# Sorted token numbers and gates by one-hot products in place of scatters, with the first gathers issued one stage earlier

## The chip, the cores and the metric

The kernel runs on the 8 cores of one Trainium2 chip. Each pair of cores has one of four sequences; a core owns 2048 of its 4096 tokens and needs nothing from the others after the start. The metric is the device time of the slowest core in microseconds (us). Engines are named PE (matrix products), DVE, ACT and POOL (elementwise work), SP (a queue that issues transfers). POOL also issues transfers: the indirect ones, whose rows are picked by a list of numbers.

## The reference, cut to what matters

A decoder layer: attention and a gated recurrence, an output projection with a residual and a layer norm, which gives `h`, and then a mixture of experts. Each token takes its best group out of 4 and, inside it, its best 2 of 4 experts:

```python
def hierarchical_moe(h, router_w1, router_b1, router_w2, router_b2, w_gate, w_up, w_down):
    ...
    p_group = softmax(xt @ router_w1 + router_b1)
    pg, gsel = lax.top_k(p_group, 1)
    ...
    pe, esel = lax.top_k(softmax(logits2, axis=-1), TOPK_IN_GROUP)
    weights = pg * (pe / jnp.sum(pe, axis=-1, keepdims=True))
    ...
    for e in range(N_EXPERTS):
        he = silu(xt @ w_gate[e]) * (xt @ w_up[e])
        y = y + gates[:, e:e + 1] * (he @ w_down[e])
```

The result is normalized again, `layer_norm(alpha * h + y)`.

## The kernel before, in words

The program has stages with a barrier between them: projections, scalars, rounds of attention and recurrence (`build_mix`), then `build_output` and `build_experts`. The change touches these two.

`build_output` runs over 16 tiles of 128 own tokens, written as a software pipeline in steps: each engine has its own loop, and an engine executes its instructions in the order written. For tile t PE makes the projection (`mix`, 16 products of yT and wout), DVE adds the residual that SP loads as `xt` (line 1585, key `res`) and takes statistics (`mv`), ACT normalizes (`nrm`, after the statistics of the next tile in its order), POOL multiplies by g and adds b (`h`), and SP stores the rows to `s_h` in DRAM. PE transposes them in float32 (`ht`), DVE and ACT copy the halves (`hT`), and PE makes the router's logits (`lg`, float32, weights `wr`, 20 columns).

SP's loop is one queue: at step t it waits for `h` of tile t-3, stores it to `s_h`, then loads `xt` of tile t and one piece of the first group's expert weights (`we`, 512 KB each).

After every fourth tile DVE runs `route(b)` (line 1518) for 512 tokens: the one-hot row of the best group (OH), the gates of the four experts of that group (GR, about half of the instructions), and from two small products of PE (`rank`: a strict triangle and a sum over the tiles before) the token's place within its group. POOL then scatters the token numbers, 4 bytes each, to these places in the DRAM list `s_id`, in four indirect transfers a batch (line 1669), which were issued one or two steps later behind `h` of a tile. SP stores the gates as rows of 16 floats to `s_g`.

At the end DVE works out from the groups' counts (`cnt`) how many tiles of 128 each group fills and which expert weights each of the NTILE = 19 tiles of the sorted list needs (`wu`). POOL waits for all scatters and gathers the sorted list as 19 rows of 128 numbers (`idt`, line 1677), PE transposes them, and DVE writes them as integers (`ids`). After the barrier `build_experts` starts.

`build_experts` runs over the 19 tiles with 4 experts each, 76 steps. POOL gathers the tile's rows X from `s_h` and the gates XG from `s_g` (lines 1889 and 1891), and the weights of each expert into `C.we` (line 1898); a weight row whose number is out of bounds is not moved, which is how a tile with the same group as the one before keeps its weights. PE makes the gate and up products (8 products of 512 columns), ACT the silu (`sg`), DVE `he` from it, the gate column of XG and the up half; PE transposes `he` and makes the down products. DVE, ACT and DVE normalize, and POOL scatters the rows to the output. X has 6 buffers, the weights one for each of the 4 experts: the load for the next tile waits until PE has read the expert's weights for this one (`d`).

Waits are semaphores: `Eng.wait_ge` holds a wait for the next instruction, `then` in DVE's code makes the next instruction wait for the last.

## Time and profile before

| what | value |
|---|---|
| runs | 1573.59, 1587.36, 1586.41 us; median 1586.41 |
| profiled execution | 1574.98 us |
| its slowest core, core 4 | span 1573.3 us, mean granted clock 0.890 |
| spans of cores 0 to 7 | 1555.8, 1573.2, 1561.6, 1541.1, 1573.3, 1545.9, 1572.6, 1562.6 us |
| busy, share of the span | PE 72%, DVE 58%, ACT 52%, POOL 48% |
| longest landing of an `xt` load, cores 0 to 7 | 26.1, 33.3, 39.6, 30.2, 28.8, 25.3, 35.3, 26.7 us |

The profile shows one execution on core 4. The span runs from the first to the last instruction; the execution's time is 1.7 us more. The granted clock is that of TensorE as a share of its upper level (2.4 GHz); 0.50 is its lower level (1.2 GHz). In the views a line such as L95 is that of a helper which records the operation (L95 a tensor-tensor operation, L103 one with a scalar, L86 a matrix product, L89 a transpose, L92 an activation, L106 a copy, L113 a plain transfer); the tiles' names tell the work apart (r before a name marks the router's small tiles, as in rL and rOH).

### The profile page before, as it was taken

Reading aid. Unit: us, or ns where it says so; the run is one execution under the profiler, and the core shown is the slowest. Engines: PE = TensorE matmul, PEld = TensorE weight load, DVE = VectorE, ACT = ScalarE, POOL = GpSimd, SP = SyncE. Lnnn points to the kernel's source line nnn. Section 1 sums busy time; section 2 is a strip of 40 time slices with the busy share of each in tenths; the row PEclk is TensorE's granted clock in tenths of the full one; section 3 lists DMA queues with packets and bytes.
Section 4 is the critical chain, followed back from the end, with each engine's and each line's share of the span. In section 5 each row is a group of like instructions: output and inputs, shape, how many; then the busy total and the mean of one; then the engine's idle time right before and its main releaser. Section 6 shows DMA issues by size and latency. Waiting matters only on the chain. (4 is left out here: it accounts for less than half of the span.)

```text
span 1573.3 us, 26289 instructions; the slowest of 8 cores (1541.1 to 1573.3 us)
## 1 busy us (share of the span) xinstructions
PE 1130.6 (72%) x9952; PEld 733.3 (47%) x9952; DVE 920.0 (58%) x1827; ACT 825.3 (52%) x1565; POOL 754.8 (48%) x844
## 2 busy tenths in 40 slices
PE   1889898898768787877887885861641486968685
PEld 0445444444356676776776772531341132423242
DVE  0788878888747677777777763343333143534244
ACT  0556656566557777777777872211110263636364
POOL 2555655555455656656656541642331352535252
PEclk9999999999879999999999997885855698979798
DMA  9964445453274544544654204656845125251510
GB/s 152 163 131 100 91 81 117 96 107 71 61 125 79 92 80 81 100 76 82 104 79 85 54 3 126 214 103 73 113 59 19 41 71 191 69 203 52 212 46 33
DMA packets 123070, 150.77 MB, mean 96 GB/s; under 512 B 62149, under 2 KB 96318, under 8 KB 121408
## 3 DMA queue, kind: packets, MB, share of 16 engines
q0 software_dynamic: 40224, 79.12, 25.3%
q1 hardware_dynamic: 82720, 69.97, 22.3%
q8 instruction: 79, 1.29, 0.4%
q14 instruction: 47, 0.39, 0.1%
HBM read 264.89 MB, written 58.50 MB: 206 GB/s over the span
## 5 line engine op out<-in xcount | busy, mean ns | idle before, releaser
L103 DVE SCALAR_TENSOR_TENSOR AC<-RAW,cw,AC 128x512 f32<-128x512 f32 (+1 forms) x288 | 251.9, 875 | 105.9 <-ACT RAW L92 88.9
L86 PE MATMUL ps<-yT,W 128*128 128x512 bf16 (+2 forms) x1280 | 242.6, 342 | 40.7 <-DMA W<-w_mix 38.3
L86 PE MATMUL ps<-we,xT 128*128 128x512 bf16 x608 | 159.6, 410 | 70.1 <-DMA we<-s_we,wu 61.5
L92 ACT ACTIVATE PT<-ps 128x512 bf16<-128x512 f32 x288 | 170.0, 596 | 53.9 <-PE ps L86 52.7
L86 PEld LDWEIGHTS ps<-yT,W 128*128 128x128 bf16 x1280 | 119.3, 99 | 125.8 <-DMA W<-w_mix 34.0
L1898 POOL DMA_INDIRECT we<-s_we,wu x76 | 81.9, 1078 | 164.3 <-PE ps L86 116.5
L86 PE MATMUL ps<-qT,kT 128*128 128x256 bf16 x576 | 144.9, 278 | 0.0
L106 DVE CAST B<-ps 128x512 bf16<-128x512 f32 x128 | 88.3, 690 | 80.3 <-PE ps L86 78.8
L86 PEld LDWEIGHTS ps<-we,xT 128*128 128x128 bf16 x608 | 58.3, 103 | 157.9 <-DMA we<-s_we,wu 83.2
L103 DVE SCALAR_TENSOR_TENSOR he<-sg,XG,ps 128x256 bf16<-128x256 f32 x76 | 36.0, 473 | 160.6 <-ACT sg L92 153.0
L86 PE MATMUL ps<-biasT,ident_bf 128*128 128x256 bf16 x512 | 129.4, 279 | 0.0
L86 PE MATMUL ps<-vaug,PT 128*128 128x129 bf16 x1152 | 115.5, 223 | 11.9 <-DVE ytk L95 7.9
L86 PE MATMUL ps<-W,yT 128*128 128x512 bf16 (+1 forms) x640 | 103.4, 307 | 0.0
L95 POOL TENSOR_TENSOR HR<-HR,g 128x1024 f32<-128x1024 f32 x16 | 37.6, 2351 | 133.7 <-ACT HR L92 133.7
L92 ACT ACTIVATE A<-ps 128x512 bf16<-128x512 f32 (+1 forms) x160 | 94.7, 592 | 5.4 <-PE ps L86 3.9
L103 DVE SCALAR_TENSOR_TENSOR HR<-xt,ps 128x512 f32<-128x512 f32 x32 | 20.7, 683 | 127.9 <-DMA xt<-x_own 106.8
L92 ACT ACT_TABLE_LOAD x42 | 53.9, 1283 | 75.4 <-PE ps L86 37.7
L95 POOL TENSOR_TENSOR Z<-ic,Bd 64x256 bf16<-64x256 bf16 x64 | 51.3, 801 | 80.4 <-DVE Boff L95 76.5
L92 ACT ACTIVATE sm<-mv,eps 128x1 f32<-128x1 f32 x16 | 4.7, 295 | 158.1 <-DVE sm L103 127.6
L92 ACT ACTIVATE AC<-ps,cw 128x512 f32<-128x512 f32 (+1 forms) x96 | 58.9, 614 | 54.0 <-PE ps L86 53.9
L86 PEld LDWEIGHTS ps<-vaug,PT 128*128 128x128 bf16 x1152 | 77.6, 99 | 15.6 <-issue 3.9
L86 PE MATMUL ps<-we,heT 128*128 128x512 bf16 x304 | 84.9, 406 | 0.0
(280 smaller groups left out, 2829.3 us busy)
## 6 DMA issues: line engine op xcount, KB each, us to landing
s_we<-w_e POOLq DMA_DIRECT2D x48, 512.0 KB, 6.1
yT<-xT POOLq DMA_DIRECT2D x8, 1024.0 KB, 14.2
Pbc<-s_P SPq DMA_DIRECT2D x32, 256.0 KB, 5.0
xt<-x_own SPq DMA_DIRECT2D x16, 512.0 KB, 8.4
s_h<-HR SPq DMA_DIRECT2D x16, 512.0 KB, 10.6
we<-s_we SPq DMA_DIRECT2D x12, 512.0 KB, 8.1
W<-w_mix POOLq DMA_DIRECT2D x4, 1280.0 KB, 48.4
s_k<-OUT SPq DMA_DIRECT2D x32, 128.0 KB, 2.8
```

Of the source, the lines that this page charges most:

```text
L86: return self.put(self.e.matmul(out, lhsT=lhsT, rhs=rhs, start=start, stop=stop, **k))
L92: return self.put(self.e.activation(out=out, in_=in_, func=func, **k))
L95: return self.put(self.e.tensor_tensor(out=out, in0=in0, in1=in1, op=op))
L103: return self.put(self.e.scalar_tensor_tensor(out=out, in0=in0, scalar=scalar, in1=in1, op0=op0, op1=op1))
L106: return self.put(self.e.tensor_copy(out=out, in_=in_))
L1898: ld_w[x].inc(e.indirect_dma_start(out=C.we[:, x, :], out_offset=None, in_=C.s_we, in_offset=bass.IndirectOffsetOnAxis(ap=C.wu[:, i, x:x + ...
```

## The change

Four things change.

1. The scatters to `s_id`, the gather `idt`, the fill of `s_id` at the start and the stores to `s_g` are gone. A token's place in its group is split on DVE into a multiple of 128 (KH) and a rest, and the rest becomes a one-hot row of 128 columns (LOH, float32, one for each of the 16 tiles). At the end three masks (MM: does this token's column of the sorted list equal column i; the same times the partition; the same times the tile) are multiplied on PE with LOH, 16 products summed in one bank, and give the sorted token numbers, with FAR for places that no token takes.
2. `route` is split in two: `places` (the place and LOH, which now waits for the rank products ahead of the gates) and `gates`. The last batch's gates come after `ids`.
3. The gates go the same way: GM is the mask times the gates, 16 more products with LOH sum to the sorted gates, and DVE copies them to `C.xg`, from which the expert stage reads its gate columns; the XG gathers are gone.
4. POOL gathers X of the first two tiles and the first tile's weights inside `build_output`, as soon as `ids` and `wu` stand and the last stores to `s_h` have landed, and not after the barrier.

```diff
             def places(b):
...
+                dve.wait_ge(products, 'rank', b)
+                then(dve.tt(RK[:], bank(7)[:, 0:16].rearrange("p (a b) -> p a b", a=4), OH, ALU.mult), 'RK', b)
+                PO = s4['pos'][:]
+                then(dve.put(e.tensor_reduce(out=PO, in_=RK[:], axis=AX.X, op=ALU.add)), 'pos', b)
+                then(dve.tt(ge[:], PO.unsqueeze(2).to_broadcast([128, 4, 16]), K[:, M_K:M_K + 16].unsqueeze(1).to_broadcast([128, 4, 16]), ALU.is_ge), 'ge', b)
+                then(dve.put(e.tensor_reduce(out=KH[:, 4 * b:4 * b + 4], in_=ge[:], axis=AX.X, op=ALU.add)), 'kh', b)
+                then(dve.stt(s4['lo'][:], KH[:, 4 * b:4 * b + 4], -128.0, PO, ALU.mult, ALU.add), 'lo', b)
+                vec.inc(dve.tt(LOH[:, 4 * b:4 * b + 4, :], s4['lo'][:].unsqueeze(2).to_broadcast([128, 4, 128]),
+                               K[:, M_R:M_R + 128].unsqueeze(1).to_broadcast([128, 4, 128]), ALU.is_equal), 'loh', b)
...
-                vec.inc(dve.tt(GR[:, 4 * b:4 * b + 4, 0:4], GT[:], w4(s4['den'][:]), ALU.mult), 'gates', b)
-                dve.wait_ge(products, 'rank', b)
-                then(dve.tt(RK[:], bank(7)[:, 0:16].rearrange("p (a b) -> p a b", a=4), K[:, M_GOFF:M_GOFF + 16].rearrange("p (a b) -> p a b", a=4), ALU.add), 'RK', b)
-                then(dve.tt(RK[:], RK[:], OH[:], ALU.mult), 'rk2', b)
-                then(dve.put(e.tensor_reduce(out=s4['pos'][:], in_=RK[:], axis=AX.X, op=ALU.add)), 'pos', b)
...
+                vec.inc(dve.tt(GR[:, 4 * b:4 * b + 4, :], GT[:], w4(s4['den'][:]), ALU.mult), 'gates', b)
...
+            then(dve.tt(MM[:, :, 0, :], t16(col[:]), k3(M_I, NTILE).unsqueeze(1).to_broadcast([128, N, NTILE]), ALU.is_equal), 'MM0')
+            vec.inc(dve.ts(MM[:, :, 1, :], MM[:, :, 0, :], P, ALU.mult), 'MM1')
+            vec.inc(dve.tt(MM[:, :, 2, :], MM[:, :, 0, :], t16(k3(M_I, N)), ALU.mult), 'MM')
...
+            vec.inc(dve.copy(C.ids[:], idv[:, 0, :]), 'ids')
+            gates(3)
+            dve.wait_ge(vec, 'gates', 3)
+            vec.inc(dve.tt(GM[:], MM[:, :, 0, :].unsqueeze(3).to_broadcast([128, N, NTILE, 4]), GR[:].unsqueeze(2).to_broadcast([128, N, NTILE, 4]), ALU.mult), 'GM')
+            dve.wait_ge(products, 'xg')
+            vec.inc(dve.copy(C.xg[:], bank(6)[:, 0:4 * NTILE]), 'xg')
...
-                t = step - 5
-                if 0 <= t < N and t % 4 == 3:
-                    b = t // 4
-                    pool.wait_ge(st_pad, 0)
-                    for j in range(4):
-                        pool.wait_ge(vec, 'posu', b)
-                        pool.flush()
-                        sc_i[b % 2].inc(e.indirect_dma_start(
-                            out=C.s_id, out_offset=bass.IndirectOffsetOnAxis(ap=posu[b % 2][:, j:j + 1], axis=0),
-                            in_=K[:, M_TID + 4 * b + j:M_TID + 4 * b + j + 1], in_offset=None, bounds_check=bound, oob_is_err=False), b, j)
...
+            for q in range(N - NHR, N):
+                pool.wait_ge(st_h[q % NHR], q)
+            pool.wait_ge(vec, 'wu')
+            pool.wait_ge(vec, 'ids')
+            pool.wait_ge(ld['we'], 11)
...
-                if q % 4 == 1 and q > 4:
-                    b = q // 4 - 1
-                    sp.wait_ge(vec, 'gates', b)
-                    st_g.inc(sp.dma(C.s_g[b * 512:(b + 1) * 512, :].rearrange("(t p) g -> p t g", p=128), GR[:, 4 * b:4 * b + 4, :]), b)
```

On POOL, the end of `build_output` and the start of `build_experts`. `HR` are the rows of a tile (`h`), the branches are the stage's end, and a count behind a row says how often it repeats. Before:

```order
L95 TENSOR_TENSOR HR<-HR,b 128x1024
L1669 DMA s_id<-moe,posu 8192x1 x8
L1677 DMA idt<-s_id,rowu 19x128
L1431 UNCONDITIONAL_BRANCH
L1878 UNCONDITIONAL_BRANCH
L1889 DMA X<-s_h,ids 128x1024
L1891 DMA XG<-s_g,ids 128x16
L1898 DMA we<-s_we,wu 128x6144 x4
L1889 DMA X<-s_h,ids 128x1024
```

and after:

```order
L95 TENSOR_TENSOR HR<-HR,b 128x1024
L1688 DMA X<-s_h,ids 128x1024
L1692 DMA we<-s_we,wu 128x6144 x4
L1688 DMA X<-s_h,ids 128x1024
L1428 UNCONDITIONAL_BRANCH
```

The six gathers move from behind the stage's end to ahead of it, and the last two batches' scatters and the list's gather are gone.

On SP, around the first routing of `build_output`: the store of tile 5's rows and the load of tile 8's `xt`. Before:

```order
L113 DMA s_h<-HR 128x1024
L113 DMA s_g<-GR 128x4x16
L113 DMA xt<-x_own 128x1024
L113 DMA we<-s_we 128x2048
L113 DMA s_h<-HR 128x1024
```

and after:

```order
L113 DMA s_h<-HR 128x1024
L113 DMA xt<-x_own 128x1024
L113 DMA we<-s_we 128x2048
L113 DMA s_h<-HR 128x1024
L113 DMA xt<-x_own 128x1024
```

The `s_g` store, which waited for the batch's gates, no longer stands ahead of the `xt` load.

On PE, the end of `build_output`, from the last logits. Before:

```order
L86 MATMUL ps<-wr,h32T 128x20 x16
L86 MATMUL ps<-rOHb,rtri 128x16
L86 MATMUL ps<-rPRE,rones 128x16
L86 MATMUL ps<-rPRE,rones 128x4
L89 MATMUL ps<-ident_f,idt 128x19
L1431 UNCONDITIONAL_BRANCH
```

and after:

```order
L86 MATMUL ps<-wr,h32T 128x20 x16
L86 MATMUL ps<-rPRE,rones 128x4
L86 MATMUL ps<-rOHb,rtri 128x16
L86 MATMUL ps<-rPRE,rones 128x16
L86 MATMUL ps<-rMM,rLOH 128x57 x16
L86 MATMUL ps<-GM,rLOH 128x76 x16
L1428 UNCONDITIONAL_BRANCH
```

The counts' product moves ahead of the rank products, and two groups of 16 float32 products take the place of the transpose.

## Rows read from the trace of the kernel before

**Rows 1.** The table by stretches of core 4: each engine's busy time, clock, DMA.

```profile
955.00:1190.00 235.00, 125.17 (x646) 84.26 (x646) 85.11 (x220) 36.56 (x71) 87.76 (x46) 0.70 0.65 117
...
1190.00:1243.00 53.00, 2.58 (x16) 1.65 (x17) 16.98 (x77) 4.74 (x6) 13.14 (x13) 0.50 0.21 26
```

**Rows 2.** The list of waits, 955 to 1230: total us, times, longest.

```profile
DVE HR L103 <- DMA xt<-x_own: 106.8, 12, 29.8
```

**Rows 3.** DVE's instructions in order of time: start, length, idle time before.

```profile
1007.53 1.29 DVE L103 SCALAR_TENSOR_TENSOR HR<-xt,ps 128x512 f32<-128x512 f32 x2 [6.35 <-DMA xt<-x_own]
...
1021.81 1.28 DVE L103 SCALAR_TENSOR_TENSOR HR<-xt,ps 128x512 f32<-128x512 f32 x2 [3.85 <-DMA xt<-x_own]
...
1035.93 0.17 DVE L106 CAST posu<-rpos 128x4 uint32<-128x4 f32 x1
...
1041.38 1.28 DVE L103 SCALAR_TENSOR_TENSOR HR<-xt,ps 128x512 f32<-128x512 f32 x2 [5.28 <-DMA xt<-x_own]
...
1078.67 1.28 DVE L103 SCALAR_TENSOR_TENSOR HR<-xt,ps 128x512 f32<-128x512 f32 x2 [29.83 <-DMA xt<-x_own]
...
1156.27 1.29 DVE L103 SCALAR_TENSOR_TENSOR HR<-xt,ps 128x512 f32<-128x512 f32 x2 [18.12 <-DMA xt<-x_own]
```

**Rows 4.** The timeline around the first scatter, POOL and SP.

```profile
1050.84 1.08 POOL L1669 DMA_INDIRECT s_id<-moe,posu  x1 [0.18 <-issue]
...
1051.10 1.43 SPq L113 DMA_DIRECT2D xt<-x_own  x1
```

**Rows 5.** The table by stretches around that scatter; last columns DMA share, GB/s.

```profile
1040.00:1045.00 5.00, 3.96 (x21) 1.82 (x21) 3.31 (x7) 0.83 (x3) 0.00 (x0) 1.00 1.00 388
...
1050.00:1080.00 30.00, 8.17 (x50) 4.97 (x48) 1.33 (x3) 0.01 (x1) 9.40 (x7) 0.72 1.06 67
...
1065.00:1070.00 5.00, 0.00 (x0) 0.00 (x0) 0.00 (x0) 0.00 (x0) 0.00 (x0) 0.50 0.63 48
```

**Rows 6.** The view of the tile xt, its loads.

```profile
DMA to landing us min/median/max: 4.3/8.4/28.8
```

**Rows 7.** The timeline from the last logits to the first expert product.

```profile
1190.39 0.24 DVE L95 TENSOR_TENSOR rL<-ps,rb 128x80 f32<-128x80 f32 x1 [9.06 <-PE ps L86]
...
1193.71 0.20 PE L86 MATMUL ps<-rOHb,rtri 128*128 128x16 bf16 x1 [3.36 <-DVE rPRE L95]
...
1196.46 0.18 DVE L95 TENSOR_TENSOR GR<-rGT,rden 128x16 f32<-128x16 f32 x1
...
1221.89 1.20 POOL L1677 DMA_INDIRECT idt<-s_id,rowu  x1 [18.94 <-issue]
...
1225.16 0.18 DVE L106 CAST ids<-ps 128x19 uint32<-128x19 f32 x1 [21.48 <-PE ps L89]
...
1226.15 1.28 ACT L92 ACT_TABLE_LOAD   x1 [31.28 <-PEq L1720]
...
1240.48 1.06 ACT L92 ACTIVATE Xb<-X 128x1024 bf16<-128x1024 f32 x1 [6.76 <-DMA X<-s_h,ids]
...
1241.45 1.00 ACT L92 ACTIVATE xT<-ps 128x1024 bf16<-128x1024 bf16 x1
...
1242.51 1.89 PE L86 MATMUL ps<-we,xT 128*128 128x512 bf16 x4 [7.69 <-ACT xT L92]
```

**Rows 8.** DVE in the expert stage, one 128x1024 pass.

```profile
1324.97 1.22 DVE L95 TENSOR_TENSOR X<-X,g 128x1024 f32<-128x1024 f32 x1
```

**Rows 9.** PE's router logits, two tiles' worth, before and in the last tile.

```profile
1052.85 1.86 PE L86 MATMUL ps<-wr,h32T 128*128 128x20 f32 x16
...
1186.76 3.60 PE L86 MATMUL ps<-wr,h32T 128*128 128x20 f32 x16 [4.47 <-ACT h32T L92]
```

**Rows 10.** The expert stage: POOL's issues in one tile, PE in another.

```profile
1352.85 1.00 POOL L1891 DMA_INDIRECT XG<-s_g,ids  x1 [0.30 <-issue]
...
1354.37 1.00 POOL L1898 DMA_INDIRECT we<-s_we,wu  x1 [0.51 <-issue]
...
1271.59 1.90 PE L86 MATMUL ps<-we,xT 128*128 128x512 bf16 x8 [0.51 <-DMA we<-s_we,wu]
```

More of the change, by code:

```diff
@@ L159, in declare_dram @@
     C.s_h = nc.dram_tensor('s_h', [TOWN, D], F32).ap()
-    C.s_g = nc.dram_tensor('s_g', [TOWN, GCOLS], F32).ap()
-    C.s_id = nc.dram_tensor('s_id', [4 * TOWN, 1], F32).ap()
     C.s_P = nc.dram_tensor('s_P', [NTL, 512], F32).ap()
@@ L1352 @@
 NTILE = 19
-GCOLS = 16
 NX = 6
@@ L1357 @@
 NHR = 5
[L1358 to L1359 removed]
+M_I, M_P, M_K, M_E4, M_R = 0, 19, 20, 84, 88
+M_COLS = 216
 def host_moe_consts():
@@ L1407, in build_output @@
     PRE = sb('rPRE', [128, 5, 4], BF16)
-    posu = [sb('posu%d' % i, [128, 4], U32) for i in range(2)]
+    OHA = sb('rOHA', [128, NT_OWN, 4], F32)
+    KH = sb('rKH', [128, NT_OWN], F32)
+    ge = sb('rge', [128, 4, 16], F32)
+    LOH = sb('rLOH', [128, NT_OWN, 128], F32)
+    sg = sb('rsg', [128, NT_OWN, 4], F32)
+    col = sb('rcol', [128, NT_OWN], F32)
+    MM = sb('rMM', [128, NT_OWN, 3, NTILE], F32)
+    idv = sb('ridv', [128, 3, NTILE], F32)
     cnt = {n: sb('c' + n, [128, 4], F32) for n in ('n', 'nt', 'c')}
@@ L1467, in _ @@
                         pe.wait_ge(vec, 'PRE', b)
+                        if b == 3:
+                            products.inc(pe.mm(bank(7)[:, 16:20], ones[:], PRE[:, 4, :], True, True), 'cnt')
                         pe.mm(bank(7)[:, 0:16], tri[:], OHb[:].rearrange("p a b -> p (a b)"), True, False)
                         products.inc(pe.mm(bank(7)[:, 0:16], ones[:], PRE[:, 0:4, :].rearrange("p a b -> p (a b)"), False, True), 'rank', b)
-            pe.wait_ge(vec, 'RK', 3)
-            products.inc(pe.mm(bank(7)[:, 16:20], ones[:], PRE[:, 4, :], True, True), 'cnt')
-            pe.wait_ge(vec, 'n')
-            pe.wait_ge(ld_id, 0)
-            products.inc(pe.tr(bank(7)[:, 32:32 + NTILE], idt[0:NTILE, :], C.ident_f[0:NTILE, 0:NTILE]), 'ids')
+            pe.wait_ge(vec, 'loh', 3)
+            pe.wait_ge(vec, 'MM')
+            for t in range(N):
+                ins = pe.mm(bank(7)[:, 64:64 + 3 * NTILE], LOH[:, t, :], MM[:, t].rearrange("p a b -> p (a b)"), t == 0, t == N - 1)
+            products.inc(ins, 'ids')
+            pe.wait_ge(vec, 'GM')
+            for t in range(N):
+                ins = pe.mm(bank(6)[:, 0:4 * NTILE], LOH[:, t, :], GM[:, t].rearrange("p a b -> p (a b)"), t == 0, t == N - 1)
+            products.inc(ins, 'xg')
         @block.scalar
@@ L1516, in then, with places @@
                 dve.wait_ge(vec, *key)
-            def route(b):
-                D1, OH, L2, E2, KP, GT, RK = (f[n] for n in ('D1', 'OH', 'L2', 'E2', 'KP', 'GT', 'RK'))
-                w4 = lambda ap: ap.unsqueeze(2).to_broadcast([128, 4, 4])
+            w4 = lambda ap: ap.unsqueeze(2).to_broadcast([128, 4, 4])
+            def places(b):
+                D1, RK = f['D1'], f['RK']
+                OH = OHA[:, 4 * b:4 * b + 4, :]
                 dve.wait_ge(ld['rb'], 0)
@@ L1534, in route @@
                     then(dve.tt(OH[:, :, g], OH[:, :, g], U, ALU.mult), 'oh', b, g)
-                then(dve.copy(OHb[:], OH[:]), 'OHb', b)
+                then(dve.copy(OHb[:], OH), 'OHb', b)
                 if b == 0:
@@ L1643, in _ @@
             dve.wait_ge(products, 'ids')
-            vec.inc(dve.copy(C.ids[:], bank(7)[:, 32:32 + NTILE]), 'ids')
+            then(dve.copy(idv[:], bank(7)[:, 64:64 + 3 * NTILE].rearrange("p (a b) -> p a b", a=3)), 'idv')
+            then(dve.ts(idv[:, 0, :], idv[:, 0, :], -FAR, ALU.mult, FAR, ALU.add), 'idf')
+            then(dve.stt(idv[:, 1, :], idv[:, 2, :], 128.0, idv[:, 1, :], ALU.mult, ALU.add), 'idp')
+            then(dve.tt(idv[:, 0, :], idv[:, 0, :], idv[:, 1, :], ALU.add), 'idn')
+            vec.inc(dve.copy(C.ids[:], idv[:, 0, :]), 'ids')
[4 more added lines that the diff above has]
+            vec.inc(dve.copy(C.xg[:], bank(6)[:, 0:4 * NTILE]), 'xg')
         @block.gpsimd
@@ L1834, in _ @@
             dve = Eng(e)
-            for i in range(NX):
-                dve.memset(XG[i][:], 0.0)
+            for i in range(2, NX):
                 vec.inc(dve.memset(X[i][:], 0.0), 'X0', i)
@@ L1890, in gather @@
                                                      in_offset=bass.IndirectOffsetOnAxis(ap=C.ids[:, i:i + 1], axis=0), bounds_check=bound, oob_is_err=False), i)
-                ld_g[i % NX].inc(e.indirect_dma_start(out=XG[i % NX][:], out_offset=None, in_=C.s_g,
-                                                      in_offset=bass.IndirectOffsetOnAxis(ap=C.ids[:, i:i + 1], axis=0), bounds_check=bound, oob_is_err=False), i)
             def weights(i, x):
-                if i >= 1:
-                    pool.wait_ge(products, 'd', 4 * (i - 1) + x)
+                pool.wait_ge(products, 'd', 4 * (i - 1) + x)
                 pool.flush()
@@ L1899, in weights @@
                                                  in_offset=bass.IndirectOffsetOnAxis(ap=C.wu[:, i, x:x + 1], axis=0), bounds_check=wbound, oob_is_err=False), i)
-            gather(0)
-            for x in range(4):
-                weights(0, x)
-            gather(1)
             for s in range(N + 8):
```

89 lines of the change are left out of this document (35 added, 54 removed).

## The prediction

> **What bounds the kernel now.** I read the page of the slowest core first; no engine is busy for more than 72% of its span of 1573.3 us, so the answer lies in stages. The change touches the last two, output and experts. The table by stretches shows the output stage up to its last router logits (955 to 1190) and the step from there to the first expert product (1190 to 1243) [rows 1]. In the first, PE works 125 of 235 us at a mean granted clock of 0.70 while DMA moves 117 GB/s; in the second nearly everything stands still for 53 us.
>
> The list of waits says on whom the output stage waits: DVE waits 106.8 us for `xt`, in 12 places, the longest 29.8 us [rows 2]. DVE's own instructions show where: from 1007.5 to 1021.8 two tiles take 14.3 us, so 7.15 each. The step to the next, 19.6 us to 1041.38, contains the routing of four tiles (until 1035.9+0.17 = 1036.1) and then a wait of 5.28 us. Then come waits of 29.83 us and, before the last tile, 18.12 us [rows 3]. The timeline of SP and POOL shows what happened just before the long one: at 1050.84 POOL begins the first of four scatters of token numbers into `s_id`, and at 1051.10 SP issues the `xt` load that DVE gets at 1078.67, 27.6 us later [rows 3, 4]. In the 5 us from 1040, before the scatters, the DMA engines move 388 GB/s; in the 30 us from 1050 they are recorded as fully busy and move 67 [rows 5]. An `xt` load lands in 4.3 us at best and 8.4 in the median [rows 6], and in 28.8 beside 512 rows of 4 bytes. I take the scatters as the cause of the slow stretches: in this core each comes right behind a batch of them, and the table ahead has a landing of 25 us or more for every core.
>
> **The change part by part.** *Scatters and the `s_g` stores out of the output stage.* The loop that sets the pace is: `xt(t)` is issued by SP after `h(t-3)`; `h(t-3)` needs ACT's normalization, which stands behind the statistics of tile t-2. So the addition of tile t follows that of t-2 by 14.3 us [rows 3] while a load lands undisturbed. SP's order before has the `s_g` store, which waits for the gates, ahead of the next `xt`; that order goes, so after a routing DVE finds its tile waiting. What is late next is the routing itself. It gets longer: six instructions of `places` come ahead of the gates, five small ones and one of 128x512. From 128x80 in 0.24 us and 128x1024 in 1.22 [rows 7, 8] a 128x512 takes 0.24+432x0.00104 = 0.69; small ones cost some 0.2 with the gap, I take 0.21 (15 of them fill the 2.93 us from the rank product at 1193.71 to the end of the gates at 1196.64 [rows 7]). Four small ones at its end go. With some 0.4 us in which DVE now waits for the rank product, hidden by the gates before, that is 0.69+0.21+0.4 = 1.3 us a batch, all of it on DVE's path.
>
> Then tile by tile: tile 8 at 1036.1+1.3 = 1037.4 (before 1041.38). Tile 9 about 5 us behind it, as PE has two products, transposes and logits to catch up. Tile 10 at 1037.4+14.3 = 1051.7 (before 1078.67), tile 11 at about 1057. The next routing makes the step from 11 to 12 again 1037.4-1021.8 = 15.6 us: tile 12 at about 1073. One cycle of four tiles is 14.3+5+15.6 = 35 to 36 us; tile 15 comes at 1073+14.3+5 = 1092.3, before 1156.27. That is 64.0 us. From there to the last logits the routing costs its 1.3 more, and PE's wait of 4.47 us for ACT's late copy [rows 9] goes with the scatter that was issued just ahead of it: 3.2 more. **67.2 us.** Its bounds: if a load takes the median 8.4 us instead of some 4.5 [rows 6], four loops of two tiles are 3.5 longer or a little more, 14 us less; on the other side the waits themselves sum to 106.8, but the 7.15 us loop remains, so I allow 5 more.
>
> *The last batch.* Before, from the logits' sum at 1190.39 to the first expert product at 1242.51 it is 52.1 us: of it, POOL's gather of the sorted numbers waits 18.94 us for the scatters to land, ids stand at 1225.34, the barrier's first ACT instruction is at 1226.15, and ACT has its second tile only after X's second gather [rows 7]. After, counted from the same sum: the rank product ends at 3.7; `places` 5 small ones and one 0.69, 5.45; counts and starts, 7 small ones, 6.9; column numbers 3, 7.55; the three masks of 304 columns at 0.24+224x0.00104 = 0.47 each, 8.95; 16 products of LOH with the masks; five small ones, 1.05, to the ids. Then, off the gathers' path but on the barrier's: gates 2.9, GM of 1216 columns 1.4, 16 products, a copy 0.2, the barrier 0.8 (1225.34 to 1226.15), ACT's table load 1.28, two Xb of about 1.0 each, xT 1.0 and 0.2 to the product [rows 7, 8].
> Float32 products of this kind stand in the trace as two records each: 16 records of `wr` with 20 columns take 3.60 us in the last tile, at the lower clock level (1.2 GHz, granted 0.50 [rows 1]), and 1.86 us in an earlier tile, at what must be the upper one (2.4 GHz) [rows 9]; I take it that their time is that of their weight loads. The two groups of 16 products have 32 records each: 7.2 us if 57 and 76 columns hide behind the loads, 3.7 at the upper level, 14.4 if every record doubles. The stretch was all at 0.50; I take 8. Sum: 8.95+8+1.05+2.9+1.4+8+0.2+0.8+1.28+2.0+1.0+0.2 = 35.8 us. **Gain 52.1-35.8 = 16.3 us**, between 3.5 (14.4 twice) and 24.9 (3.7 twice). The gathers don't bind: before, ACT had its second tile 15.1 us after the ids (1225.34 to 1240.48 [rows 7]), with two XG gathers in between; at 18+15.1 = 33 it has it about when it wants it. POOL's wait for the last `s_h` stores and `we` holds nothing else, as POOL has no work behind it.
>
> *No XG gathers.* In the expert stage POOL issues, per tile, `we`, X, XG and then the next `we`, 1.3 us apart; that second `we` starts 1.3 us later than it needs to, and PE waits for it, 0.51 us in a usual tile [rows 10]. What is late next is DVE's `he`, behind ACT's table loads, and, where the group changes, the transfer of 1.5 MB itself. I count 0.5 us in the 14 tiles without a change of group: **7 us**; bounds 0 and 17x1.3 = 22. The wait of `he` for XG falls away unnoticed, hidden by the longer one for `sg`.
>
> Two memsets of X move to the start of the output stage, where DVE waits for `moe` anyway; `moe` grows by 92 columns and may cost up to 0.5 us. I put both at nothing.
>
> **Sum.** 67.2+16.3+7 = 90.5 us. The profiled execution took 1574.98 us (span 1573.3 and 1.7 around it) and lies 11.4 below the median of the runs, 1586.41. So 1484.5 against the one and 1495.9 against the other; I take the middle, **1490**.
>
> **The rivals.** (1) *The slow stretch is not the scatters' doing.* SP's own traffic (`s_h`, `xt`, `we`, each 512 KB) is in flight then, too. If so, the stalls stay and only the last batch and XG gain: 1574.98-23.3 = 1552, or 1563 from the median; say 1557. For it: the packets in those stretches are SP's. Against it: the same three transfers ran at 388 GB/s ten microseconds earlier [rows 5]. The Trainium skill ("DMA: Bandwidth & Descriptors", section "SWDGE vs HWDGE vs iDMA") says that POOL's and SP's descriptors feed different queues inside each DMA engine and that the engine takes them in turn; by that, 512 rows of 4 bytes would take only their turn, a small share, and this rival would be the forecast. The trace bears it out badly: the rate falls from 388 to 67 GB/s [rows 5]. Chance 0.08.
> (2) *Half of it stays*, because stores to HBM and loads crowd each other once the stage runs tighter: half of 67.2 is 34, so 1524. Chance 0.08.
> (3) *Slower:* the crowding is SP's alone and the tighter stage never gets out of it. From tile 9 on 22 transfers of 524 KB remain, 11.5 MB. At the 67 GB/s of the slow stretch they take 172 us and the stage ends 29 us later than before, which the 23.3 us make up; at 48 GB/s, the rate of its middle [rows 5], 240 us, 97 later, and the kernel ends at 1574.98+97-23 = 1649. It ends slower below some 63 GB/s. Against it speaks that tiles 4 to 9 carry the same load without it. Chance 0.02.
> (4) *The forecast*, 0.82.
>
> **How the numbers follow.** The low end is the forecast's: 1484.5 less 8.6 (warm products) and 15 (XG at its bound) is 1461. The high end takes slow products (12.8), no gain from XG (7) and the longer loads (14) from 1495.9: 1530, which takes in (2). What is left out is (1), (3) and a little of the ends. A measurement here tells about 1% from no change. Faster by over 1%: all of (4) and (2) and most of (1), 0.95; within 1%: 0.03; slower: 0.02.
>
> **What would show it.** Right: no wait of DVE for `xt` over 8 us after tile 8; tiles 8, 12 and 15 at 82, 118 and 137 us after the stage's start (955); DMA never at 67 GB/s while fully busy; from the last sum of logits to the first expert product 30 to 42 us; POOL's second `we` of a tile right behind X. Wrong: `xt` waits of 20 us with no scatter in the program, or products of LOH at over half a microsecond a record.

## The result, and the profile after

The changed kernel takes 1496.87 us (median of 10 runs, 1487.84 to 1524.36), the kernel before 1577.11 (median of 10, 1572.84 to 1615.71). The ratio is 0.948 (95% interval 0.944 to 0.952). The forecast was 1490 us.

The profiled execution took 1492.08 us; its slowest core is core 4 again, with a span of 1490.4 us. Since both profiles show core 4, they can be laid side by side. The table by stretches (core 4; PE, PEld, DVE, ACT and POOL busy, then the granted clock, DMA's share and GB/s) shows the output stage whole, the 30 us that were the slow stretch of [rows 5], and the step to the first expert product:

```profile
955.00:1135.00 180.00, 121.24 (x654) 80.87 (x653) 96.87 (x254) 37.51 (x74) 76.02 (x34) 0.75 0.45 153
...
1050.00:1080.00 30.00, 19.12 (x111) 11.66 (x111) 20.08 (x56) 6.76 (x14) 15.03 (x7) 0.77 0.60 211
...
1130.00:1165.00 35.00, 15.73 (x77) 14.87 (x76) 17.76 (x72) 4.55 (x6) 6.58 (x6) 0.50 0.11 30
```

The DMA engines move 211 GB/s at a share of 0.60 where they moved 67 at 1.06 [rows 5]. The list of waits (total us, times, longest) and the view of the tile `xt` say the same of the loads, 25.8 us of waiting where there were 106.8 [rows 2], and 11.3 us for the slowest landing where there were 28.8 [rows 6]:

```profile
DVE HR L103 <- DMA xt<-x_own: 25.8, 6, 7.8
```

```profile
DMA to landing us min/median/max: 4.0/4.9/11.3
```

DVE's instructions in order of time (start, length, idle time before) give the dates of the tiles. Tile 0's sum stands at 977.82, 4.6 us later than before (973.2). The change has little to do with that: SP's first load of `xt` is already issued 4.3 us later (960.3 against 956.0), behind stages that the change leaves alone.

```profile
1029.35 0.23 DVE L95 TENSOR_TENSOR rL<-ps,rb 128x80 f32<-128x80 f32 x1
...
1041.65 1.29 DVE L103 SCALAR_TENSOR_TENSOR HR<-xt,ps 128x512 f32<-128x512 f32 x2
...
1056.67 1.28 DVE L103 SCALAR_TENSOR_TENSOR HR<-xt,ps 128x512 f32<-128x512 f32 x2 [5.11 <-PE ps L86]
...
1078.86 1.29 DVE L103 SCALAR_TENSOR_TENSOR HR<-xt,ps 128x512 f32<-128x512 f32 x2
...
1099.66 1.29 DVE L103 SCALAR_TENSOR_TENSOR HR<-xt,ps 128x512 f32<-128x512 f32 x2 [3.37 <-DMA xt<-x_own]
```

The first line is the routing's first instruction; the sums are those of tiles 8, 10, 12 and 15. Before, those of tiles 8, 10 and 15 stood at 1041.38, 1078.67 and 1156.27 [rows 3]. The waits of 29.83 and 18.12 us are gone.

The timeline from the last logits on answers to [rows 7]:

```profile
1123.40 6.86 PE L86 MATMUL ps<-wr,h32T 128*128 128x20 f32 x32
1130.29 0.24 DVE L95 TENSOR_TENSOR rL<-ps,rb 128x80 f32<-128x80 f32 x1 [6.81 <-PE ps L86]
...
1139.10 7.08 PE L86 MATMUL ps<-rMM,rLOH 128*128 128x57 f32 x32 [5.23 <-DVE rMM L95]
...
1147.10 0.18 DVE L106 CAST ids<-ridv 128x19 uint32<-128x19 f32 x1
...
1148.34 1.12 POOL L1688 DMA_INDIRECT X<-s_h,ids  x1 [26.82 <-DVE rL L95]
...
1151.69 7.11 PE L86 MATMUL ps<-GM,rLOH 128*128 128x76 f32 x32 [5.52 <-DVE GM L95]
...
1155.44 1.00 POOL L1688 DMA_INDIRECT X<-s_h,ids  x1 [0.31 <-issue]
1158.84 0.24 DVE L106 COPY xg<-ps 128x76 f32<-128x76 f32 x1 [7.20 <-PE ps L86]
1160.69 1.28 ACT L92 ACT_TABLE_LOAD   x1 [12.33 <-PEq L1728]
...
1161.98 2.00 ACT L92 ACTIVATE Xb<-X 128x1024 bf16<-128x1024 f32 x2
...
1165.24 3.17 PE L86 MATMUL ps<-we,xT 128*128 128x512 bf16 x7 [1.12 <-ACT xT L92]
```

From the sum of the last logits to the first expert product it is 1165.24-1130.29 = 34.95 us, where it was 52.1. Both `Xb` run back to back, so X is there when the barrier falls.

One core is one sample, so I read the same three dates (first sum of tile 0, sum of the last logits, first product of `we`) for all eight cores of every profile. The means, in us; "ratio" is to the kernel before in the same set of runs:

| kernel | output stage | last logits to first product | experts | ratio (95% interval) |
|---|---|---|---|---|
| before | 212.7 | 54.7 | 321.0 | |
| after | 154.2 | 35.0 | 316.4 | 0.948 (0.944 to 0.952) |
| e1_scatter | 216.3 | 40.8 | 318.1 | 0.978 (0.969 to 0.987) |
| e2_outside | 162.2 | 35.5 | 318.0 | 0.942 (0.933 to 0.951) |
| e3_spaced | 163.7 | 35.5 | 316.0 | 0.939 (0.930 to 0.947) |
| e4_rows64 | 163.4 | 35.4 | 317.8 | 0.936 (0.926 to 0.947) |
| e5_gates_store | 164.8 | 35.0 | 317.1 | 0.938 (0.936 to 0.941) |
| e6_xg_back | 154.6 | 35.0 | 318.1 | 0.931 (0.928 to 0.933) |
| e7_late_gathers | 153.6 | 43.4 | 315.5 | 0.934 (0.931 to 0.938) |
| e8_bf16 | 153.7 | 29.9 | 317.8 | 0.930 (0.927 to 0.933) |
| a1_after (after again) | 152.9 | 35.0 | 317.8 | 0.934 (0.930 to 0.939) |
| b1_before_rows64 | 166.0 | 41.7 | 318.7 | 0.948 (0.943 to 0.954) |
| c1_bf16_loads_first | 141.4 | 30.0 | 318.0 | 0.924 (0.920 to 0.928) |

The means of the experts' stage hide a wide spread: in the profile of the changed kernel its eight cores take 308.2 to 325.2 us, and core 4 takes 325.2 us there and 313.4 in a1_after.

The experiments ran in three sets, each on a chip of its own: e1 to e4, e5 to e8 and the rest. The kernel before took 1603.35, 1605.26 and 1600.28 us in them, 23 to 28 more than in the set of the result, while the changed kernel, run again in the third set alone, took 1499.36, only 2.5 more. So I hold the experiments against its ratio there, 0.934; that it holds in the first two sets, too, is assumed, and the stages of the profiles are the firmer ground. The expectations of the first two sets were written with 0.948.

### The profile page after: what moved, and what is told of

Same layout as the page of the kernel before. It is cut to its first block and busy times, and to the rows that moved or that the text cites. A ratio compares the mean times of both kernels' runs of the same rounds, so it can differ in the third digit from the quotient of the medians.

```text
span 1490.4 us, 26354 instructions; the slowest of 8 cores (1469.0 to 1490.4 us)
## 1 busy us (share of the span) xinstructions
PE 1135.9 (76%) x10015; PEld 738.2 (50%) x10015; DVE 926.8 (62%) x1828; ACT 825.8 (55%) x1565; POOL 719.1 (48%) x807
## 5 line engine op out<-in xcount | busy, mean ns | idle before, releaser
L86 PE MATMUL ps<-we,xT 128*128 128x512 bf16 x608 | 159.3, 410 | 56.1 <-DMA we<-s_we,wu 54.6
L92 ACT ACTIVATE PT<-ps 128x512 bf16<-128x512 f32 x288 | 170.1, 597 | 54.7 <-PE ps L86 53.3
L1898 POOL DMA_INDIRECT we<-s_we,wu x72 | 76.9, 1068 | 183.9 <-PE ps L86 154.4
L103 DVE SCALAR_TENSOR_TENSOR he<-sg,xg,ps 128x256 bf16<-128x256 f32 x76 | 36.0, 474 | 143.9 <-ACT sg L92 140.3
L86 PE MATMUL ps<-vaug,PT 128*128 128x129 bf16 x1152 | 114.7, 223 | 12.3 <-DVE ytk L95 8.2
L86 PE MATMUL ps<-we,heT 128*128 128x512 bf16 x304 | 81.7, 394 | 0.0
L92 ACT ACTIVATE OUT<-AC 128x512 bf16<-128x512 f32 (+1 forms) x96 | 53.6, 558 | 44.0 <-DVE AC L103 43.4
L86 PE MATMUL ps<-wout,yT 128*128 128x512 bf16 x256 | 66.4, 420 | 12.6 <-DMA wout<-s_wo 12.6
```

The lines of the kernel that those rows point to most:

```text
L86: return self.put(self.e.matmul(out, lhsT=lhsT, rhs=rhs, start=start, stop=stop, **k))
L92: return self.put(self.e.activation(out=out, in_=in_, func=func, **k))
L103: return self.put(self.e.scalar_tensor_tensor(out=out, in0=in0, scalar=scalar, in1=in1, op0=op0, op1=op1))
L1898: ld_w[x].inc(e.indirect_dma_start(out=C.we[:, x, :], out_offset=None, in_=C.s_we, in_offset=bass.IndirectOffsetOnAxis(ap=C.wu[:, i, x:x + ...
```

## The experiments

**My theory** was that the landing of the 4-byte rows slows every other transfer. The rival was that SP's own order and traffic do.

**e1_scatter**: the scatters of the first three batches come back into the changed kernel, to a list that nobody reads, with four small DVE instructions a batch that make their places. POOL's part of the edit:

```diff
...
+                t = step - 5
+                if 0 <= t < N and t % 4 == 3 and t // 4 < 3:
+                    b = t // 4
+                    for j in range(4):
+                        pool.wait_ge(vec, 'posu', b)
+                        pool.flush()
+                        sc_i[b % 2].inc(e.indirect_dma_start(
+                            out=C.s_id, out_offset=bass.IndirectOffsetOnAxis(ap=posu[b % 2][:, j:j + 1], axis=0),
+                            in_=K[:, M_TID + 4 * b + j:M_TID + 4 * b + j + 1], in_offset=None, bounds_check=sbound, oob_is_err=False), b, j)
...
```

> The changed kernel with the scatters of the first three batches put back where they stood (512 rows of 4 bytes each batch, to places in a DRAM list that nobody reads), with their four small DVE instructions; nothing waits for them but POOL ahead of its first gathers. If the scatters slow all other transfers: waits of DVE for xt of 15 to 30 us come back behind batches 1 and 2, the output stage grows by 45 to 65 us, ratio to the kernel before about 0.98 to 0.99 (the changed kernel stands at 0.948). If the order on SP (the store of gates ahead of the next load) held the loads, or SP's own traffic crowded itself: at most 5 us more than the changed kernel, ratio 0.948 to 0.952.

Measured: 1569.17 us, ratio 0.978 (0.969 to 0.987), and the output stage is 216.3 us, as long as before. On the profiled core 5, the waits for `xt`, the landings of `xt` and then of the scatters' rows, and the 30 us from the first of these scatters are like those of the kernel before (106.8 us of waiting, a slowest landing of 28.8, a median of 21.4 for the scatters' rows, and 67 GB/s at a share of 1.06):

```profile
DVE HR L103 <- DMA xt<-x_own: 109.3, 9, 36.8
```

```profile
DMA to landing us min/median/max: 4.2/6.6/37.1
```

```profile
DMA to landing us min/median/max: 19.6/31.4/41.8
```

```profile
1060.00:1090.00 30.00, 10.96 (x70) 6.97 (x69) 2.19 (x5) 2.22 (x4) 10.35 (x7) 0.77 1.14 62
```

No store of the gates was put back, and SP's order is the changed kernel's. The scatters alone bring the slow stretch back. On the other cores whose trace gives the landing of their rows its median is 16 to 31 us.

**e2_outside, e3_spaced, e4_rows64**: what of a scatter is it? The same twelve transfers as in e1, in e2 with all places out of bounds (POOL issues, no row lands), by one line:

```diff
+                    then(dve.ts(ps4[:], ps4[:], 1.0, ALU.mult, 1048576.0, ALU.add), 'ps5', b)
```

in e3 with places 512 bytes apart:

```diff
+    C.s_id = nc.dram_tensor('s_id', [4 * TOWN * 128, 1], F32).ap()
...
+                    then(dve.ts(ps4[:], ps4[:], 128.0, ALU.mult, 0.0, ALU.add), 'ps5', b)
```

and in e4 with rows of 16 floats, 64 bytes, side by side:

```diff
-    C.s_id = nc.dram_tensor('s_id', [4 * TOWN * 1, 1], F32).ap()
+    C.s_id = nc.dram_tensor('s_id', [4 * TOWN * 1, 16], F32).ap()
...
-                            in_=K[:, M_TID + 4 * b + j:M_TID + 4 * b + j + 1], in_offset=None, bounds_check=sbound, oob_is_err=False), b, j)
+                            in_=K[:, M_TID + 4 * b + j:M_TID + 4 * b + j + 16], in_offset=None, bounds_check=sbound, oob_is_err=False), b, j)
```

> As the first, but 1048576 is added to every place, so all rows lie out of bounds and nothing is written; POOL issues the same 12 transfers. If it is the landing of the rows in DRAM that slows the others: time of the changed kernel plus the issues and five small DVE instructions a batch, 1 to 5 us, ratio 0.948 to 0.952, no long wait for xt. If it is POOL's issue or the queue's work on descriptors: as the first run, 0.98 to 0.99.

> As the first, but the places are multiplied by 128, so that each 4-byte row has 512 bytes of DRAM for itself. If many small writes side by side into the same few hundred bytes are the slow thing: ratio near 0.95, waits for xt under 10 us. If each small write is slow by itself, wherever it goes: as the first run, 0.98 to 0.99, landings of the scatters of 15 to 30 us.

> As the first, but each row is 16 floats (64 bytes) wide, so rows of one batch stand side by side without sharing 64 bytes. If sharing is the slow thing, 0.95 to 0.955; if the count of 512 rows is, whatever their width, as the first run, 0.98 to 0.99; a value between says that narrow rows cost by their bytes.

Measured: 1508.13, 1503.47 and 1504.59 us. The output stage is 162.2, 163.7 and 163.4 us, so all three keep the gain but 8 to 11 us. The waits for `xt`, in this order (the changed kernel has 25.8 us in its first profile and 39.7 in its second):

```profile
DVE HR L103 <- DMA xt<-x_own: 31.8, 7, 8.4
```

```profile
DVE HR L103 <- DMA xt<-x_own: 44.7, 9, 10.4
```

```profile
DVE HR L103 <- DMA xt<-x_own: 45.4, 9, 9.5
```

The landings of the scatters' rows in e3 and, from core 4, in e4:

```profile
DMA to landing us min/median/max: 2.1/3.8/5.4
```

```profile
DMA to landing us min/median/max: 2.1/3.4/5.4
```

The scatters of e3 land in 3.8 us in the median, those of e1 in 31.4. As many rows, each of 4 bytes, from the same instructions: only their distance differs. So it is neither POOL's issue, nor the number of rows, nor that a row is small. It is small rows that lie side by side. The Trainium skill ("DMA: Bandwidth & Descriptors", section "Specifications") says that below 512 bytes a transfer is read, changed and written back. The rows of e3 and e4 are below it, too, and land fast, so in this kernel that alone is not the price. What happens to neighbouring rows on their way into memory was not shown. How the cost goes between 4 and 64 bytes of pitch was not tried. The 8 us that even e2 costs, where 1 to 5 were expected, go to what it adds for a batch, five DVE instructions and four issues on POOL; they were not taken apart.

**e5_gates_store**: the gates' stores come back on SP, as rows of 16 floats. SP's part of the edit:

```diff
...
+                if q % 4 == 1 and 4 < q < 16:
+                    b = q // 4 - 1
+                    sp.wait_ge(vec, 'gates', b)
+                    st_g.inc(sp.dma(C.s_g[b * 512:(b + 1) * 512, :].rearrange("(t p) g -> p t g", p=128), GR[:, 4 * b:4 * b + 4, :]), b)
...
```

> The changed kernel, with the stores of the gates of the first three batches put back on SP as rows of 16 floats: SP waits for the gates of a batch and sends 512 rows of 64 bytes before the next load of x. Nothing reads them. What was called the crowding of the output stage could have come from this wait in SP's order as well as from the scatters. If the landing of 4-byte rows is the cause (theory), xt loses at most the few us by which the gates come behind SP's turn: 0 to 5 us a batch, 0 to 15 us in all, so 1497 to 1512 us, ratio to the kernel before 0.948 to 0.957, and no wait of DVE for xt over 8 us. If SP's order was the cause (rival), waits of 12 to 29 us come back on xt and the ratio is 0.98 or above. Below the changed kernel: not expected from either.

Measured: 1504.32 us, ratio 0.938 (0.936 to 0.941), against 0.934 for the changed kernel in the third set. The output stage is 164.8 us, 10.6 to 11.9 more than in the two profiles of the changed kernel. The waits for `xt`:

```profile
DVE HR L103 <- DMA xt<-x_own: 44.2, 10, 8.7
```

The longest is a little over the 8 us expected, and 8.1 in the second profile of the changed kernel. So SP's order costs some 11 us of the stage, as the theory had it, and makes no slow stretch; the medians, of different sets, differ by 5 us.

**b1_before_rows64**: the kernel before, with nothing changed but the pitch of the list.

```diff
-    C.s_id = nc.dram_tensor('s_id', [4 * TOWN, 1], F32).ap()
+    C.s_id = nc.dram_tensor('s_id', [4 * TOWN, 16], F32).ap()
...
-    idt = sb('idt', [NTILE, 128], F32)
+    idt = sb('idt', [NTILE, 128, 16], F32)
...
-            products.inc(pe.tr(bank(7)[:, 32:32 + NTILE], idt[0:NTILE, :], C.ident_f[0:NTILE, 0:NTILE]), 'ids')
+            products.inc(pe.tr(bank(7)[:, 32:32 + NTILE], idt[0:NTILE, :, 0], C.ident_f[0:NTILE, 0:NTILE]), 'ids')
...
```

> The kernel before, with nothing but the pitch of the scattered table changed: each token number is a row of 16 floats (64 bytes) in place of one of 4 bytes, and the gather of the sorted numbers reads rows of 2048 floats and PE takes every sixteenth. All scatters, their waits, the stores and gathers of the gates stay. If the landing of 4-byte rows side by side is what cost the kernel before its time (theory), the output stage falls from 213 us and more to 165 to 178 (163.4 with such scatters in the changed kernel, and about 10 for the stores of the gates), the tail by 5 to 15 us, and the ratio is 0.94 to 0.965: most of the change's gain from the pitch alone. If something else in that kernel's order held it (rival), the output stage stays above 200 us and the ratio above 0.98.

Measured: 1523.42 us, ratio 0.948 (0.943 to 0.954). By the ratios that is 5.2 of the 6.6% that the changed kernel gains in this set (by the medians 76.9 of 100.9 us), from the pitch alone. By stages, against the first profile of the kernel before, it takes 46.7 us from the output stage and 13.0 from the last batch. In its timeline (core 5) POOL's gather of the sorted numbers, which waited 18.94 us for the scatters [rows 7], waits 2.19; but 19 rows of 8 KB then take some 9 us to land, where 19 of 512 bytes took 2.9:

```profile
1157.16 0.97 POOL L1669 DMA_INDIRECT s_id<-moe,posu  x1 [0.27 <-issue]
...
1160.32 1.20 POOL L1677 DMA_INDIRECT idt<-s_id,rowu  x1 [2.19 <-issue]
...
1169.73 0.29 PE L89 MATMUL ps<-ident_f,idt 19*128 19x19 f32 x1 [17.48 <-DMA idt<-s_id,rowu]
1170.06 0.18 DVE L106 CAST ids<-ps 128x19 uint32<-128x19 f32 x1 [11.21 <-PE ps L89]
```

**b0_before**: the kernel before once more, for a second profile.

> The kernel before once more, for a second profile. If the chip's extra 28 us lie in the landing of 4-byte rows, the output stage is 225 to 245 us in the mean of the cores (212.7 in the first profile) and the stages ahead of it start it at 970 to 980 us as before. For the third term of the prediction (gathers of the gates): if they cost something, the expert stage is 320 us or more again, against 315.5 to 318.1 in the profiles of the changed kernel; if the 321.0 of the first profile was only spread, 315 to 319.

Measured: 1599.97 us, ratio 0.997 (0.993 to 1.001). Its profiled execution, with a span of 1608.2 us, lies above the median, so its stages (220.3, 57.7 and 323.1 us in the mean of the cores) decide nothing; the output stage is below the 225 to 245 us expected all the same. Why the kernel before varies by 28 us between sets, and the changed one does not, stays open; the landing of the rows is a candidate that no run shows.

**a1_after**: the changed kernel once more.

> The changed kernel once more, beside the kernel before on the chip of the other experiments, where the kernel before took 1603 to 1605 us and not 1577. If that chip is slower only where 4-byte rows land, the changed kernel takes its usual 1490 to 1500 us and the ratio is 0.930 to 0.935; if it is slower everywhere, 1520 to 1526 us and 0.948. It is the yardstick for the runs that add something to the changed kernel: by the stages of the profiles, output stage 154 us in the mean of the cores, 35.0 us from the last logits to the first expert product, 316 us from there.

Measured: 1499.36 us, ratio 0.934 (0.930 to 0.939): the kernel before alone is slower in this set.

**e6_xg_back**: a gather of gates of 64 bytes a row behind X, and DVE's wait for it, in tiles 2 to 18; `he` still takes its factors from `xg`. POOL's part of the edit:

```diff
...
+                ld_g[i % NX].inc(e.indirect_dma_start(out=XG[i % NX][:], out_offset=None, in_=C.d_ln[0].rearrange("p (a b) -> (p a) b", b=16),
+                                                      in_offset=bass.IndirectOffsetOnAxis(ap=C.ids[:, i:i + 1], axis=0), bounds_check=bound, oob_is_err=False), i)
...
```

> The changed kernel, with the gather of the gates of tiles 2 to 18 put back in the expert stage behind each gather of X: 128 rows of 64 bytes of another table, at the same row numbers, with DVE's wait for them; the numbers that are used still come from xg. If the third term of the prediction holds (0.5 us in each of 14 tiles), 5 to 8 us are lost: 1502 to 1505 us, ratio 0.951 to 0.954, and the expert stage is 331 us in place of 325. If the gathers lay under other work (rival), 0 to 1 us: ratio 0.948. If each of them held back the weights behind it on POOL by its own issue of 1.3 us, up to 22 us: ratio 0.962. The weights of a tile would leave 1.3 to 1.7 us later behind X on POOL in each case.

Measured: 1494.17 us, ratio 0.931 (0.928 to 0.933), so no loss that can be measured; the expert stage is 318.1 us against 316.4 and 317.8. Something may be there: PE's wait for `we` in this stage, in the mean of the cores, is 55.5 us before and 55.9 in b1, 49.6 and 48.9 in the two profiles of the changed kernel, and 53.1 here. But in the other eight profiles without these gathers it is 50.1 to 52.3. On core 4, of the changed kernel and then of e6:

```profile
PE ps L86 <- DMA we<-s_we,wu: 54.6, 33, 8.3
```

```profile
PE ps L86 <- DMA we<-s_we,wu: 56.9, 35, 8.1
```

So PE waits 1 to 4 us more with the gathers, by single executions, and the end of the stage sees at most 2 of them.

**e7_late_gathers**: the six first gathers go back behind the barrier. They leave `build_output`, and POOL's part of `build_experts` gets:

```diff
+            gather(0)
+            for x in range(4):
+                weights(0, x)
+            gather(1)
             for s in range(N + 8):
```

> The changed kernel, with the first six gathers (X of tiles 0 and 1, the weights of expert slot 0) issued behind the barrier in the expert stage, as in the kernel before, and not ahead of it. They then can't run while PE makes the gates. If they lie on the path that sets the end (theory: in the changed kernel the ids are there about 10 us before the gates, and the first rows land in that time), the time from the last logits sum to the first expert product grows from 35 us to 43 to 47: 8 to 12 us lost, 1505 to 1509 us, ratio 0.953 to 0.956. If the barrier and the gates hide them anyhow (rival), 0 to 3 us, ratio 0.948 to 0.950.

Measured: 1499.91 us, ratio 0.934 (0.931 to 0.938), the same as the changed kernel by the time. The step to the first product is 43.4 us on average (43.1 to 43.8 over the cores) against 35.0, at the low end of the theory's range. The profiled core 5 shows the barrier falling right behind the gates and ACT then waiting twice for X:

```profile
1166.87 0.24 DVE L106 COPY xg<-ps 128x76 f32<-128x76 f32 x1 [7.20 <-PE ps L86]
1167.72 1.28 ACT L92 ACT_TABLE_LOAD   x1 [11.27 <-PEq L1713]
...
1173.20 1.06 ACT L92 ACTIVATE Xb<-X 128x1024 bf16<-128x1024 f32 x1 [4.20 <-DMA X<-s_h,ids]
...
1179.48 1.06 ACT L92 ACTIVATE Xb<-X 128x1024 bf16<-128x1024 f32 x1 [5.22 <-DMA X<-s_h,ids]
```

That 8.4 us of a stage do not come out as 8 in the ratio lies within the intervals, which reach 5 us to each side in this set and 7 in the set of the changed kernel. In the profiled executions it does come out: the span, in the mean of the cores, is 1489.1 us against 1479.4 and 1481.8 in the two of the changed kernel.

**e8_bf16**: the operands of the one-hot products in bfloat16; the gates are rounded to it.

```diff
...
-    GM = sb('GM', [128, NT_OWN, NTILE, 4], F32)
+    GM = sb('GM', [128, NT_OWN, NTILE, 4], BF16)
...
```

and so for `LOH` and `MM`.

> The changed kernel with both operands of the two groups of one-hot products in bfloat16 instead of float32. The numbers below 256 stay exact; the gates are rounded to bfloat16. If the 7.1 us of each group is set by the float32 passes of PE (theory: 32 records for 16 products), a group takes 1.7 to 4 us, 3 to 5.5 us less each, and since the ids and the gates both lie on the path to the first expert product, the gain is 5 to 11 us: 1486 to 1492 us, ratio 0.941 to 0.946. If the gathers, not the second group, are what is late (rival), only the first group's 3 to 5.5 us show: ratio 0.945 to 0.947. If the products take as long in bfloat16 (PE's own slow clock or its start), no change: ratio 0.948.

Measured: 1491.51 us, ratio 0.930 (0.927 to 0.933), 29.9 us to the first product in place of 35.0. The timeline (core 0):

```profile
1145.54 0.95 PE L86 MATMUL ps<-rMM,rLOH 128*128 128x57 bf16 x16 [5.16 <-DVE rMM L95]
...
1153.13 1.20 PE L86 MATMUL ps<-GM,rLOH 128*128 128x76 bf16 x16 [6.63 <-DVE GM L95]
1154.36 0.24 DVE L106 COPY xg<-ps 128x76 f32<-128x76 f32 x1 [1.29 <-issue]
...
1156.87 1.00 POOL L1688 DMA_INDIRECT X<-s_h,ids  x1 [0.30 <-issue]
1162.00 1.28 ACT L92 ACT_TABLE_LOAD   x1 [12.21 <-PEq L1728]
```

Both groups lose 6 us. Of the first group's, 5.1 show, as DVE is then still busy with the weights' rows. Of the second's, nothing does: the gates stand at 1154.60 and the barrier falls at 1162.00, 4.1 us after POOL's last issue. In the changed kernel it falls 4.25 us after that (1155.44+1.00 to 1160.69), and on the eight cores of either kernel 4.1 to 4.5 us, while the gates lie 1.5 to 1.7 us ahead of it in the one and 7.4 to 7.7 in the other. So POOL with its six gathers is last at the barrier in both, and the second group of products lies under its issues in this run: the rival of the expectation.

**c1_bf16_loads_first**: e8, and SP loads `xt` of tile t ahead of its store of `h` of tile t-3.

```diff
                 q = t - 3
+                if t < N:
+                    if t >= 3:
+                        sp.wait_ge(vec, 'res', t - 3, 1)
+                    ld_x[t % 3].inc(sp.dma(xt[t % 3][:], C.d_xown[t * 128:(t + 1) * 128, :]), t)
                 if 0 <= q < N:
                     sp.wait_ge(pol, 'h', q)
                     st_h[q % NHR].inc(sp.dma(C.s_h[q * 128:(q + 1) * 128, :], HR[q % NHR][:]), q)
                 if t >= N:
                     continue
-                if t >= 3:
-                    sp.wait_ge(vec, 'res', t - 3, 1)
-                ld_x[t % 3].inc(sp.dma(xt[t % 3][:], C.d_xown[t * 128:(t + 1) * 128, :]), t)
```

> The changed kernel with the one-hot products in bfloat16 (as measured alone: 29.9 us in place of 35.0 from the last logits to the first expert product) and with SP's order turned: the load of x of tile t ahead of the store of h of tile t-3, so that it no longer waits for POOL's h but only for the sum that frees its buffer. DVE waits 25.8 us for x in six places of the output stage in the changed kernel. If these waits are on the path that sets the end (theory), 8 to 20 us go: output stage 134 to 146 us, 1472 to 1486 us, ratio 0.918 to 0.926 on the chip of the other experiments. If DVE then waits for PE or for the normalization instead (rival), the output stage stays at 152 to 155 and the ratio at 0.930. Slower is not expected.

Measured: 1479.96 us, ratio 0.924 (0.920 to 0.928), against 0.934 (0.930 to 0.939) of the changed kernel in the same set: the fastest version. The output stage goes from 153.7 us (e8) or 152.9 (a1_after) to 141.4, and the wait for `xt` is nearly gone:

```profile
DVE HR L103 <- DMA xt<-x_own: 9.7, 2, 7.8
```

## Why the prediction was right, and where it wasn't

**The output stage: 67.2 us forecast, 64.7 measured** on core 4 (217.2 to 152.5 from tile 0's sum to the last logits'), 58.5 in the mean of the cores. The mechanism holds: e1 brings the slow stretch back with the scatters alone, b1 takes 46.7 us away by their pitch alone, and e5 with SP's order alone has no such stretch. Rival (1), that SP's traffic makes it, is refuted, and with it what it took from the Trainium skill ("DMA: Bandwidth & Descriptors", section "SWDGE vs HWDGE vs iDMA"): by turns in a DMA engine, 512 rows of 4 bytes would be a small share, and the scatters of e3 are (163.7 us of stage), but those of e1 are not (216.3).

I had the scatters as the cause, but took any scatter of 4-byte rows for one. That they lie side by side is the point, and the prediction had no term for it.

The sums in it, counted from tile 0's sum: tile 8 forecast at 1037.4-973.2 = 64.2, measured 63.8; tile 10 at 78.5, measured 78.9; tile 12 at 99.8, measured 101.0; tile 15 at 119.1, measured 121.8. The routing with its 1.3 us more is 1041.65-1029.35 = 12.30 us, where it was 11.0 (from 1025.08 to 1036.10). The cycle of four tiles is 37.2 us, not 35 to 36, which makes most of the 2.5 us that are missing on core 4. The mean misses 8.7: half of that is that the stage was 212.7 us long before in the mean and 217.2 on core 4, from whose rows the sum was made. No wait for `xt` is over 4.2 us after tile 8. The wait of 4.47 us for ACT's late copy [rows 9] is gone: the logits of the last two tiles run as one piece of 6.86 us.

That the loop goes through SP's store of `h`, c1 shows from the other side: taken out of the loop, another 11.5 to 12.3 us go. The prediction named the routing as what would be late next; this link was later.

**The last batch: 16.3 us forecast, 17.2 measured** on core 4 (52.1 to 34.95), 19.7 in the mean. Of that mean, 13.0 come with b1, so from the pitch of the last scatters' rows alone. The other 6.7 do not come from the products by themselves: with products but late gathers (e7) the step is 43.4 us, 1.7 more than b1's 41.7. The ids stand earlier (17.0 us after the logits' sum on core 4 of the changed kernel, 24.6 on core 5 of b1), but the gates' products follow them ahead of the barrier, so the gain needs the gathers moved ahead of it, too, which is worth the 8.4 us of e7. The products, taken at 8 us a group, took 7.08 and 7.11: 0.22 us a record with 57 or 76 columns as with 20, so the reading of [rows 9] held in that the columns cost nothing; that the weight loads set this time is not shown. The barrier took 1.6 us and not 0.8, which took back nearly half of what the products saved against the 8 us.

One step failed: "The gathers don't bind." The rows of X were there in time, as the step had it, but POOL's six issues are what the barrier waits for, 1160.69 against gates that stand at 1159.08, and the second group of products is hidden behind them. In this kernel the step was worth 1.0 us (in e7, where POOL has nothing to issue, the barrier falls 0.61 us behind the gates, here 1.61), and the sum came out near because the two chains are nearly as long; in e8 it decides that 5.1 us are gained and not 11.

**No XG gathers: 7 us forecast, 5.6 measured** on core 4 (330.8 to 325.2), 4.6 in the mean. That this comes so near is luck: the size is not shown to be theirs, and it lies within the 12 us by which the two profiles of the changed kernel differ on this core. PE's wait for `we` shrinks, from 61.5 to 54.6 us on core 4, and POOL's timeline has the second `we` of a tile right behind X, 1.40 us after it:

```profile
1189.04 1.00 POOL L1892 DMA_INDIRECT X<-s_h,ids  x1 [0.31 <-issue]
1190.44 1.00 POOL L1898 DMA_INDIRECT we<-s_we,wu  x1 [0.39 <-issue]
```

But e6, with such gathers back, has a stage of 318.1 us and no longer time, and b1, with all of the gathers of the kernel before, 318.7; the ten profiles without them have 315.5 to 318.1. The term is rather 2 us or less; where the rest of the 4.6 comes from stays open.

**The sum.** On core 4 64.7+17.2+5.6 = 87.5 us, forecast 90.5. The start of the stage, 4.6 us later, takes it to the 82.9 us between the two profiled executions (1574.98 and 1492.08). Between the medians it is 80.2 us; that 1490 lies only 6.9 us below the measured 1496.87 owes something to luck, as the kernel before took 1577.11 us where the forecast started from the middle of 1574.98 and 1586.41. Rival (2), half a gain, and rival (3), SP's crowding, had no part: the rate in the stretch is 211 GB/s. The working of rival (3) has a slip, which touches no other number: its stage that ends 29 us later at 67 GB/s is not made up by 23.3 us, 5.7 remain, so by its own sum the kernel ends slower below some 69 GB/s and not 63.

## What to carry to other kernels

A scatter that writes single words to neighbouring places can hold up the other transfers of its core for tens of microseconds, as here the loads of `xt`; before it is taken out of a kernel, its rows can be set 64 bytes apart, which here gave some three quarters of the gain for a few changed lines. What replaces it can pay less by its own speed than by what it lets start earlier, as the products do in the last batch. Where a wait goes, ask next what each queue still holds in front of the transfer that was late: one store ahead of a load in SP's order was worth 12 us more. Of two chains that meet at a barrier only the longer is worth shortening, and the engine that issues the transfers is one of the chains.
